# Streaming encoder, odd layer: the gate's columns, logarithm and the key norms' root move to other tiles

## The chip, the cores and the metric

The kernel runs on one core of one Trainium2 chip. The metric is the device time of one execution in microseconds (us), from the start of the program to its end; the trace comes from one profiled execution of the same program, and its span runs from the first to the last instruction. TensorE is called PE, VectorE DVE, ScalarE ACT, GpSimd POOL and SyncE SP, as the profile does.

## What is computed

One inference step of a two-layer encoder for 320 tokens (256 of a prompt, 64 of a sample; five chunks of 64), model width 1024, all in float32. Each layer is a half SwiGLU FFN, a mixer and a second half FFN. The first mixer (even) is sparse attention beside a gated linear attention, the second (odd) a gated DeltaNet. The change lies in the odd mixer. Of the reference, its input side is what matters:

```
qkv, z, a, b = _split(h @ w_in, ODD_SIZES)
...
q, k, v = _split(jax.nn.silu(conv), (C_W, C_W, C_W))
q = _l2norm(q.reshape(bsz, L, C_HEADS, C_HEAD_DIM)) * (C_HEAD_DIM ** -0.5)
k = _l2norm(k.reshape(bsz, L, C_HEADS, C_HEAD_DIM))
beta = jax.nn.sigmoid(b.astype(jnp.float32))
g = -jnp.exp(a_log.astype(jnp.float32)) * jax.nn.softplus(a.astype(jnp.float32) + dt_bias.astype(jnp.float32))
```

softplus is computed as relu(x) + ln(1 + exp(-|x|)), sigmoid as 0.5 tanh(x/2) + 0.5. From g and its running sum come the decays of every chunk; from k, beta and the decays a triangular matrix for each chunk and head, which is inverted in five doubling levels. The recurrence over the chunks follows.

## The kernel before

The five engines run hand-written programs, each in its own order, and meet at semaphores. Nothing is reordered: an instruction that waits holds up all that stands behind it on its engine. Every large product is made of three float32r matmuls (high and low parts of weights and activations).

The odd projection is a loop over 32 tiles `t` of 128 output channels: tiles 0 to 7 are keys, 8 to 15 queries, 16 to 23 values (`N_CONV` = 24 tiles that go through the short convolution), 24 to 31 the output gate z. PE, DVE, ACT and POOL each have this loop, and the work of the DeltaNet is spread over its tiles by `if t == ...` lines. In one tile:

- PE multiplies (L733 to L735, 24 matmuls of 320 columns) into one of four banks, `odd_bank(t)`, and then runs what its loop lists for the tile: at 5 `gate_columns` (L1109), at 6 and 7 `gate_rows` (L1120), at 8 and 9 `head_sums_odd` (L1135), at 9 to 13 `key_products` (L1147), from 13 on `inverse_y` (L1185), `inverse_t` (L1202) and `inverse_turn` (L1213).
- ACT copies the high part of the weights for two tiles ahead in two halves (`split_mix`, L1348, w_mix<-gu) with `silu_tanh(t - 1)` (L1684) between them, then does `halo_tap(t)` (three copies, the last one RA<-PS,cols), and then the work listed for the tile.
- DVE scales the tile (`scale`, L2312; L2316 from tile 24 on), finishes the SiLU of the tile before (`silu`, L2337), runs the convolution (`conv`: L2325 and three L2328), and then the work listed for the tile, such as `columns` (L2362), `differences` (L2369, L2378), `lower` (L2403), `scalars` (L2414, L2415), `inverse_update` (L2431), `u_turned` (L2435). From tile 25 on `gate_silu(t - 1)` (L2343) stands ahead of the inverse's steps.
- POOL makes the low part of the weights (L2642) and the masks of the inverse (L2735).

What the change touches: `gate_args` and `gate_logs` on ACT compute the gate's parts in tiles 0 and 2 (L1692 to L1700). `gate_sums` on DVE, tile 2, turns them into rows. PE transposes the rows in `gate_columns` behind tile 5, `columns` on DVE copies them out of the bank, and `gate_rows(0)` behind tile 6 waits for this copy (`cols_ready`). `gate_rows(1)` behind tile 7 waits for `differences(0)` on DVE (`row_used`) and `row_exps(0)` on ACT (L1704). The square root of the inverse key norms (`hcol`, L1785) is taken on ACT, and its only reader `scalars` makes `vcol` and `ncol` from it on DVE; these are read by `value_out` in tiles 29 to 31 and by the recurrence. ACT works with tables of functions: where a function is not in the table at hand, a table load (ACT_TABLE_LOAD) is put ahead of it. `root` at tile 0 asks for a table that holds both logarithm and exponential.

The first four tiles of inverse work behind tile 24 and after wait for one another like this: ACT's `y_out(m)` copies what PE's `inverse_y(m)` made, and PE's next `inverse_y` and `inverse_t(m)` wait for it; DVE's `inverse_update(m)` follows `inverse_t(m)`, and the next `inverse_t` waits for it.

Of the kernel before, what the change touches and what calls it, by code (L numbers as in the profile page):

```python
# [28 lines left out]
ACT = mybir.ActivationFunctionType  # L29
# [53 lines left out]
N_CONV = 24  # L83
# [32 lines left out]
def build(nc, I, O):  # L116
    with ExitStack() as ctx:
# [3 lines left out]
        def sem(name):  # L121
            return ctx.enter_context(nc.semaphore(name))
# [241 lines left out]
        def growv(i):  # L364
            return rows8[:, i, :]
# [120 lines left out]
        s = {k: sem("ev_" + k) for k in names.split()}  # L486
# [850 lines left out]
        def _(sc):  # L1337
            act_ = sc.activation
            steps = [0]

            def link(ins):

                steps[0] += 1
                ins.then_inc(act_step, 1)
                sc.wait_ge(act_step, steps[0])
# [46 lines left out]
            def root(r):  # L1392
                sc.preload_act_table_set(LN_EXP)
                sc.wait_ge(norm_sum, r + 1)
                rsqrt(rstd, bank(6, T), 1.0 / D).then_inc(norm_rstd, 1)
# [33 lines left out]
            def split_mix(n, t, halves=(0, 1)):  # L1429


                j = t % 2
                sc.wait_ge(gu_loaded[n % 2], 32 * (n // 2 + 1))
                if t < 2:

                    sc.wait_ge(lo_done, halves_before(1 if n < GU_OD else 3, 0))
                raw = gu[:, n % 2, :].rearrange("p (k c) -> p k c", k=KT)[:, :, j * P:(j + 1) * P]
                early = n >= GU_OD and t in (2, 3)
                if early and t == 3:
                    sc.wait_ge(dn_done, DN_FFN[2] + KT)  # L1440
                ago = 4 if n >= GU_OD and t in (4, 5) else 2
                for half in halves:
                    if t >= 2 and not early and half == 0:
                        sc.wait_ge(mix_half, t + 1 - ago + (0 if n < GU_OD else N_EV))
                    elif t >= 2 and not early:
                        sc.wait_ge((gu_half, gu_done)[j], n + 1 - ago // 2)
                    copy(mix_parts(n, t)[:, 0, half * 512:(half + 1) * 512].rearrange("p (k c) -> p k c", k=4),
                         raw[:, 4 * half:4 * half + 4, :]).then_inc(mix_hi, 1)
# [221 lines left out]
            def odd():  # L1670
# [16 lines left out]
                g, dt = [growv(i)[0:C_H, :] for i in range(4)], cols[0:C_H, 223:224]  # L1687

                def gate_args():

                    sc.wait_ge(small_in, 96)
                    act_(cols[0:C_H, 224:225], cols[0:C_H, 222:223], ACT.Exp)  # L1692
                    sc.wait_ge(s["g_neg"], 2)
                    link(act_(g[2], g[0], ACT.Abs, bias=dt))
                    act_(g[0], g[0], ACT.Relu, bias=dt)
                    link(act_(g[2], g[2], ACT.Exp, scale=-1.0))
                    act_(g[3], g[3], ACT.Tanh, scale=0.5)

                def gate_logs():
                    act_(g[2], g[2], ACT.Ln, bias=1.0).then_inc(s["g_ln"], 1)  # L1700

                def row_exps(half):
                    sc.wait_ge(o["row_pe"], half + 1)
                    act_(expG[:, 4 * half:4 * half + 4, :], banks(4, 4, T), ACT.Exp).then_inc(o["eg"], 1)  # L1704
# [50 lines left out]
                for t in range(N_OD):  # L1755
                    ahead = t + 2 if t >= 4 else t + 4
                    if t == 0:
                        root(NORM_OD)
                    if ahead < N_OD and t not in (2, 3):
                        split_mix(GU_OD + ahead // 2, ahead, (0,))  # L1760
                    if 1 <= t <= N_CONV:
                        silu_tanh(t - 1)
                    if ahead < N_OD and t not in (2, 3):
                        split_mix(GU_OD + ahead // 2, ahead, (1,))
                    if t == 2:
                        gate_logs()
                    if t < N_CONV:
                        halo_tap(t)
                    if t == 0:
                        gate_args()  # L1770
                    if t == 6:
                        row_exps(0)
                        square(0)
                    if t == 7:
                        row_exps(1)
                    if t == 8:
                        square(1)
                        gate_exps()
                    if 8 <= t < 13:
                        decay(t - 8)  # L1780
                    if 9 <= t < 14:
                        key_rows(t - 9)
                    if t == 11:
                        sc.wait_ge(o["recip"], 2)
                        act_(hcol[:, 0:2, :], hcol[:, 0:2, :], ACT.Sqrt).then_inc(o["rstd"], 1)  # L1785
                    if 12 <= t < 17:
                        first_u(t - 12)
                    if 13 <= t < N_CONV:
                        y_out(t - 13)
                    if t == 13:  # L1790
                        square(2)
                    if t == 17:
                        square(3)
                    if N_CONV < t:
                        gate_tanh(t - 1)
                    if t == 26:
                        sc.wait_ge(o["cs_pe"], 1)
                        copy(csr[0:72, :, :], bank(3)[0:72, 0:256].rearrange("p (a c) -> p a c", a=2)).then_inc(o["cs_evac"], 1)
                    if t == 29:
                        value_out(0)  # L1800
                        value_out(1)
                    if t == 30:
                        value_out(2)
                    if t >= N_CONV:
                        for m in (11 + 2 * (t - N_CONV), 12 + 2 * (t - N_CONV)):
                            if m < 25:
                                y_out(m)
                    if t == 31:
                        value_out(3)
                        value_out(4)  # L1810
# [85 lines left out]
        def _(ve):  # L1896
# [400 lines left out]
            def odd():  # L2297
                g = [growv(i)[0:C_H, :] for i in range(4)]
# [41 lines left out]
                def gate_silu(t):  # L2340
                    i = t - N_CONV
                    ve.wait_ge(o["zt"], 2 * i + 1)
                    stt(zT[:, i, :], cring[:, i % 4, :], 1.0, zT[:, i, :], ALU.add, ALU.mult).then_inc(o["zt"], 1)  # L2343
# [68 lines left out]
                def scalars():  # L2412
                    ve.wait_ge(o["rstd"], 1)
                    stt(by_pair(vcol), sums_by_pair(0), 0.25, by_pair(colG[:, 1, :, :]), ALU.mult, ALU.mult)  # L2414
                    stt(ncol, egc, -1.0, kcol, ALU.mult, ALU.mult).then_inc(o["rstd"], 1)  # L2415
# [22 lines left out]
                for t in range(N_OD):  # L2438
                    scale(t)
                    if t == 0:  # L2440
                        gates_scaled()
                    if 1 <= t <= N_CONV:
                        silu(t - 1)
                    if t < N_CONV:
                        conv(t)
                    if t == 2:
                        gate_sums()
                    if t == 5:
                        columns()
                    if t == 6:  # L2450
                        differences(0)
                    if t == 7:
                        differences(1)
                    if t in (8, 9):
                        head_sum(t - 8)
                    if 9 <= t < 14:
                        lower(t - 9)
                    if 10 <= t < 15:
                        first_t(t - 10)
                    if t == 12:  # L2460
                        scalars()
                    if 14 <= t < N_CONV:
                        inverse_update(t - 14)
                    if 16 <= t < N_CONV:
                        u_turned(t - 16)
                    if t in (17, 18):
                        head_sum(t - 15)
                    if 19 <= t < N_CONV:
                        queries(t - 19)
                    if t > N_CONV:  # L2470
                        gate_silu(t - 1)
                    if t >= N_CONV:
                        for m in (10 + 2 * (t - N_CONV), 11 + 2 * (t - N_CONV)):
                            if m < 25:
                                inverse_update(m)
                            if m - 2 < 4 * NCH:
                                u_turned(m - 2)
# [334 lines left out]
```

## Time and profile before

| | |
|---|---|
| median of three runs | 1461.31 us (1456.26, 1461.31, 1461.53) |
| the profiled execution's own time | 1453.42 us |
| its span | 1451.7 us, 25201 instructions |
| mean granted TensorE clock | 0.986 of full speed |
| busy: PE, DVE, ACT, POOL | 97%, 61%, 41%, 25% of the span |
| odd projection (tiles 0 to 31) | about 925 to 1134 us of the span |

Between the profiled time and the span lie 1.7 us of start and end. An engine's busy share is an average over stages; what an edit is worth is read where one engine's wait ends another's.

### The profile page before, as it was taken

Reading aid. Unit: us, or ns where it says so; the run is one execution under the profiler, and the core shown is the slowest. Engines: PE = TensorE matmul, PEld = TensorE weight load, DVE = VectorE, ACT = ScalarE, POOL = GpSimd, SP = SyncE. Lnnn points to the kernel's source line nnn. Section 1 sums busy time; section 2 is a strip of 40 time slices with the busy share of each in tenths; the row PEclk is TensorE's granted clock in tenths of the full one; section 3 lists DMA queues with packets and bytes.
Section 4 is the critical chain, followed back from the end, with each engine's and each line's share of the span. In section 5 each row is a group of like instructions: output and inputs, shape, how many; then the busy total and the mean of one; then the engine's idle time right before and its main releaser. Section 6 shows DMA issues by size and latency. Waiting matters only on the chain.

```text
span 1451.7 us, 25201 instructions
## 1 busy us (share of the span) xinstructions
PE 1409.4 (97%) x9678; PEld 1376.5 (95%) x9678; DVE 885.9 (61%) x1393; ACT 590.0 (41%) x986; POOL 367.4 (25%) x345
## 2 busy tenths in 40 slices
PE   7999999999889999999999999999999989999998
PEld 7999999999769999999999999989999779999998
DVE  5666655575876666655666655667564556666632
ACT  5333323436554333322433332657433544333322
POOL 4000024776516000022000003548665332000000
PEclk9999999999899999999999999999999999999999
DMA  7655952334312655953555764222222213555751
GB/s 190 174 154 155 273 147 69 117 119 137 111 59 61 172 144 144 237 158 88 144 145 144 198 180 114 87 60 88 86 85 64 88 59 102 159 144 144 189 155 41
DMA packets 324027, 188.21 MB, mean 130 GB/s; under 512 B 10954, under 2 KB 321352, under 8 KB 323964
## 3 DMA queue, kind: packets, MB, share of 16 engines
q1 hardware_dynamic: 322080, 183.22, 45.9%
q0 software_dynamic: 1216, 3.98, 1.0%
q8 instruction: 42, 0.69, 0.2%
q10 hardware_dynamic: 668, 0.15, 0.1%
q14 instruction: 21, 0.17, 0.0%
HBM read 183.22 MB, written 4.11 MB: 129 GB/s over the span
## 4 chain that ended last, share of the span: by engine, by line
PE 92%; DVE 4%; ACT 2%; issue 1%; DMA 0%; ACTq 0%; DVEq 0%
PE PS L628 21%; PE PS L629 21%; PE PS L630 21%; PE PS L754 2%; PE PS L756 2%; PE PS L755 2%; PE PS L733 2%; PE PS L735 2%; PE PS L734 2%; PE PS L1202 2%; PE PS L1185 2%; PE PS L706 1%; PE PS L707 1%; PE PS L708 1%; DVE RA L2328 1%
## 5 line engine op out<-in xcount | busy, mean ns | idle before, releaser
L628 PE MATMUL PS<-h_hi,w_parts 128*128 128x320 f32 x1408 | 437.4, 311 | 5.3 <-issue 2.8
L629 PE MATMUL PS<-h_lo,w_parts 128*128 128x320 f32 x1408 | 435.9, 310 | 0.0
L630 PE MATMUL PS<-h_hi,w_parts 128*128 128x320 f32 x1408 | 435.8, 310 | 0.0
L628 PEld LDWEIGHTS PS<-h_hi,w_parts 128*128 128x128 f32 x1408 | 265.1, 188 | 6.6 <-issue 5.1
L629 PEld LDWEIGHTS PS<-h_lo,w_parts 128*128 128x128 f32 x1408 | 265.1, 188 | 0.3
L630 PEld LDWEIGHTS PS<-h_hi,w_parts 128*128 128x128 f32 x1408 | 265.0, 188 | 0.0
L1348 ACT ACTIVATE w_parts<-gu 128x1024 fp32r<-128x1024 f32 x176 | 176.6, 1050 | 162.2 <-PE PS L630 156.7
L628 PE MATMUL PS<-act_hi,w_parts 128*128 128x320 f32 x704 | 217.7, 309 | 0.0
L630 PE MATMUL PS<-act_hi,w_parts 128*128 128x320 f32 x704 | 217.5, 309 | 0.0
L629 PE MATMUL PS<-act_lo,w_parts 128*128 128x320 f32 x704 | 217.5, 309 | 0.0
L1912 DVE TENSOR_TENSOR w_parts<-gu,w_parts 128x1024 fp32r<-128x1024 f32 x176 | 209.1, 1230 | 4.0 <-ACT w_parts L1348 3.9
L2642 POOL TENSOR_TENSOR w_mix<-gu,w_mix 128x512 fp32r<-128x512 f32 x116 | 151.8, 1320 | 103.7 <-ACT w_mix L1348 103.5
L1348 ACT ACTIVATE w_parts<-dn 128x1408 fp32r<-128x1408 f32 x64 | 84.8, 1373 | 183.5 <-PE PS L630 183.5
L629 PEld LDWEIGHTS PS<-act_lo,w_parts 128*128 128x128 f32 x704 | 132.2, 188 | 0.0
L628 PEld LDWEIGHTS PS<-act_hi,w_parts 128*128 128x128 f32 x704 | 132.2, 188 | 0.0
L630 PEld LDWEIGHTS PS<-act_hi,w_parts 128*128 128x128 f32 x704 | 132.2, 188 | 0.0
L2630 POOL TENSOR_TENSOR RB<-xT 128x320 f32<-128x320 f32 x5 | 3.6, 719 | 497.8 <-DVE xT L1956 469.9
L1460 ACT ACTIVATE rs<-rs 128x320 f32<-128x320 f32 x88 | 41.6, 472 | 201.4 <-DVE rs L1937 201.4
L1912 DVE TENSOR_TENSOR w_parts<-dn,w_parts 128x1408 fp32r<-128x1408 f32 x64 | 118.8, 1897 | 7.2 <-ACT w_parts L1348 7.1
L1943 DVE TENSOR_TENSOR rs<-rs,PS 128x320 f32<-128x320 f32 x88 | 42.9, 488 | 129.4 <-PE PS L630 129.1
L1348 ACT ACTIVATE w_mix<-gu 128x512 fp32r<-128x512 f32 x116 | 72.3, 631 | 118.1 <-PE PS L735 61.2
L1952 DVE TENSOR_TENSOR rs<-PS,RB 128x320 f32<-128x320 f32 x32 | 15.7, 491 | 137.7 <-PE PS L630 137.7
(380 smaller groups left out, 2335.1 us busy)
## 6 DMA issues: line engine op xcount, KB each, us to landing
gu<-in_ffn_w_gate SPq DMA_DIRECT2D x88, 512.0 KB, 4.0
gu<-in_ffn_w_up SPq DMA_DIRECT2D x88, 512.0 KB, 5.2
dn<-in_ffn_w_down SPq DMA_DIRECT2D x32, 1408.0 KB, 7.1
gu<-in_od_w_in SPq DMA_DIRECT2D x32, 512.0 KB, 5.0
gu<-in_ev_w_in SPq DMA_DIRECT2D x26, 512.0 KB, 4.7
dn<-in_ev_w_out SPq DMA_DIRECT2D x4, 1024.0 KB, 5.0
dn<-in_od_w_out SPq DMA_DIRECT2D x4, 1024.0 KB, 5.3
RB<-bias_rows POOLq DMA_DIRECT2D x2, 576.0 KB, 6.3
```

The costliest lines, as they stand in the source:

```text
L628: mm(out, w_hi, hi, start=first, stop=False)
L629: mm(out, w_hi, lo, start=False, stop=False)
L630: return mm(out, w_lo, hi, start=False, stop=last)
L733: mm(out, w_hi, h_hi[:, k, :], start=(k == 0), stop=False)
L734: mm(out, w_hi, h_lo[:, k, :], start=False, stop=False)
L735: ins = mm(out, w_lo, h_hi[:, k, :], start=False, stop=(k == KT - 1))
L754: mm(out, w_hi, h_hi[:, k, :], start=(k == 0), stop=False)
L1348: return act_(out, in_, ACT.Copy, scale=scale)
L1460: act_(tanh_g[:, slot, :], gated[:, slot, :], ACT.Tanh, scale=0.5).then_inc(tanh_done, 1)
L1912: tt(w_parts[:, slot, 1, w], raw[:, slot, w], w_parts[:, slot, 0, w].bitcast(F32), ALU.subtract)\
L1943: tt(gated[:, slot, :], gated[:, slot, :], bank(2 * slot + 1, T), ALU.mult).then_inc(act_done, 1)
L2642: po.tensor_tensor(mix_parts(n, t)[:, 1, w].rearrange("p (k c) -> p k c", k=4), raw[:, 4 * half:4 * half + 4, :], mix_parts(n, t)[:, 0, w] ...
```

## The change

Three edits, all in the odd layer. On ACT the logarithm of the gate follows its exponential in tile 0, ahead of the hyperbolic tangent, and `gate_logs` in tile 2 is gone. On ACT and DVE the root of the key norms and `scalars` move from tiles 11 and 12 to tiles 24 and 25. On DVE `columns` stands at tile 4 instead of tile 5. PE's, POOL's and SP's programs stay as they are.

```
                     link(act_(g[2], g[2], ACT.Exp, scale=-1.0))
-                    act_(g[3], g[3], ACT.Tanh, scale=0.5)
-
-                def gate_logs():
-                    act_(g[2], g[2], ACT.Ln, bias=1.0).then_inc(s["g_ln"], 1)
+                    act_(g[2], g[2], ACT.Ln, bias=1.0)
+                    act_(g[3], g[3], ACT.Tanh, scale=0.5).then_inc(s["g_ln"], 1)
...
-                    if t == 2:
-                        gate_logs()
...
-                    if t == 11:
+                    if t == N_CONV:
                         sc.wait_ge(o["recip"], 2)
                         act_(hcol[:, 0:2, :], hcol[:, 0:2, :], ACT.Sqrt).then_inc(o["rstd"], 1)
...
-                    if t == 5:
+                    if t == 4:
                         columns()
...
-                    if t == 12:
-                        scalars()
...
+                    if t == N_CONV + 1:
+                        scalars()
```

What this makes of ACT's program at tiles 0 to 2, first before, from the exponential to the first conv copy of tile 2 (8x320 rows are the gate, w_mix rows the weights, L1684 the tanh of a tile):

```order
L1696 ACTIVATE RB<-RB 8x320
L1697 ACT_TABLE_LOAD
L1697 ACTIVATE RB<-RB 8x320
L1348 ACTIVATE w_mix<-gu 128x512
...
L1684 ACTIVATE PS<-RA 128x5x64
L1700 ACT_TABLE_LOAD
L1700 ACTIVATE RB<-RB 8x320
L1348 ACTIVATE PS<-PS 128x3x3
L1348 ACTIVATE PS<-cols 128x3
L1348 ACTIVATE RA<-PS,cols 128x320
L1684 ACT_TABLE_LOAD
```

and now:

```order
L1696 ACTIVATE RB<-RB 8x320
L1697 ACTIVATE RB<-RB 8x320
L1698 ACT_TABLE_LOAD
L1698 ACTIVATE RB<-RB 8x320
L1348 ACTIVATE w_mix<-gu 128x512
...
L1684 ACTIVATE PS<-RA 128x5x64
L1348 ACTIVATE PS<-PS 128x3x3
L1348 ACTIVATE PS<-cols 128x3
L1348 ACTIVATE RA<-PS,cols 128x320
```

The logarithm (L1697 now) needs no load of its own; two of the three loads are gone, and the halo copies of tile 2 follow the tanh at once.

DVE's program from the scaling of tile 4 on, before (L2312 scale, L2337 silu, L2325 and L2328 conv, L2362 the gate columns):

```order
L2312 TENSOR_TENSOR PS<-PS,RB 128x5x64
L2337 SCALAR_TENSOR_TENSOR RB<-PS,RA 128x5x64
L2325 COPY RB<-PS 128x6
L2328 SCALAR_TENSOR_TENSOR RA<-PS,cols,RA 128x320 x3
L2312 TENSOR_TENSOR PS<-PS,RB 128x5x64
L2337 SCALAR_TENSOR_TENSOR RB<-PS,RA 128x5x64
L2325 COPY RB<-PS 128x6
L2328 SCALAR_TENSOR_TENSOR RA<-PS,cols,RA 128x320 x3
L2362 COPY RB<-PS 64x40 x2
```

and now, where the same lines are four lower:

```order
L2308 TENSOR_TENSOR PS<-PS,RB 128x5x64
L2333 SCALAR_TENSOR_TENSOR RB<-PS,RA 128x5x64
L2321 COPY RB<-PS 128x6
L2324 SCALAR_TENSOR_TENSOR RA<-PS,cols,RA 128x320 x3
L2358 COPY RB<-PS 64x40 x2
L2308 TENSOR_TENSOR PS<-PS,RB 128x5x64
L2333 SCALAR_TENSOR_TENSOR RB<-PS,RA 128x5x64
```

The copy stands ahead of the scaling, SiLU and convolution of tile 5.

ACT's program behind tile 24's tanh (L1684), before (dn rows are `y_out`, L1752 is `gate_tanh`):

```order
L1684 ACTIVATE PS<-RA 128x5x64
L1348 ACTIVATE w_mix<-gu 128x512
L1348 ACTIVATE dn<-PS 128x512 x2
L1348 ACTIVATE w_mix<-gu 128x512 x2
L1752 ACTIVATE RA<-RB 128x320
```

and now (L1781 is the root, L1750 `gate_tanh`):

```order
L1684 ACTIVATE PS<-RA 128x5x64
L1348 ACTIVATE w_mix<-gu 128x512
L1781 ACT_TABLE_LOAD
L1781 ACTIVATE RB<-RB 128x20
L1348 ACTIVATE dn<-PS 128x512 x2
L1348 ACTIVATE w_mix<-gu 128x512 x2
L1750 ACT_TABLE_LOAD
L1750 ACTIVATE RA<-RB 128x320
```

The root and its table load stand ahead of `y_out(11)`, and the load back to the tanh's table ahead of `gate_tanh(24)`. On DVE `scalars` now stands between `gate_silu(24)` and `inverse_update(12)`:

```order
L2312 TENSOR_TENSOR RB<-PS,RB 128x320
L2339 SCALAR_TENSOR_TENSOR RB<-RA,RB 128x320
L2410 SCALAR_TENSOR_TENSOR RB<-RB 128x20
L2411 SCALAR_TENSOR_TENSOR RB<-RB 128x20
L2427 TENSOR_TENSOR RA<-RA,PS 128x512
```

The 128x20 rows are new in this place; before, the 128x512 row followed the 128x320 row at once.

## Rows read from the trace of the kernel before

**Rows 1.** The page's chain of work that ended last, share by engine.

```profile
PE 92%; DVE 4%; ACT 2%; issue 1%; DMA 0%; ACTq 0%; DVEq 0%
```

**Rows 2.** PE's waits, 920 to 1135 us: waiter, releaser, us, times, longest.

```profile
PE PS L1120 <- DVE RB L2362: 2.7, 1, 2.7
PE PS L1147 <- DVE RB L2403: 1.4, 1, 1.4
...
PE PS L733 <- POOL w_mix L2642: 0.5, 2, 0.3
```

**Rows 3.** Groups of ACT, 925 to 1140 us: busy us, mean ns, idle before.

```profile
L1684 ACT ACT_TABLE_LOAD x2 | 2.6, 1283 | 0.0
```

**Rows 4.** Timeline of DVE, tiles 5 and 6: start us, us, instruction.

```profile
954.59 0.39 DVE L2362 COPY RB<-PS 64x40 f32<-64x40 f32 x2
...
956.38 1.71 DVE L2328 SCALAR_TENSOR_TENSOR RA<-PS,cols,RA 128x320 f32<-128x320 f32 x3
...
959.04 1.55 DVE L2378 TENSOR_TENSOR RB<-PS,RB 128x640 f32<-128x640 f32 x2
```

**Rows 5.** Timeline of PE, behind tiles 5 to 8.

```profile
947.24 0.49 PE L1109 MATMUL PS<-ident,RB 8*64 8x8 f32 x10
...
955.02 2.61 PE L1120 MATMUL PS<-RB,ident 8*128 8x320 f32 x8 [2.75 <-DVE RB L2362]
...
962.61 2.42 PE L1120 MATMUL PS<-RB,ident 8*128 8x320 f32 x8
...
968.57 2.42 PE L1135 MATMUL PS<-ones,rs 128*128 128x1 f32 x20
```

**Rows 6.** Windows: busy us of PE, PEld, DVE, ACT, POOL; granted clock; DMA.

```profile
956.00:964.00 8.00, 8.00 (x35) 6.56 (x34) 4.29 (x10) 4.84 (x9) 2.84 (x3) 0.79 0.29 103
968.00:976.00 8.00, 8.00 (x51) 7.91 (x50) 3.19 (x8) 4.97 (x13) 3.16 (x3) 0.79 0.20 70
```

**Rows 7.** Timeline of ACT, tiles 11 and 12.

```profile
991.74 1.28 ACT L1785 ACT_TABLE_LOAD   x1
...
993.16 0.61 ACT L1348 ACTIVATE w_mix<-gu 128x512 fp32r<-128x512 f32 x1
```

**Rows 8.** Timeline of DVE, tiles 11 to 13.

```profile
988.29 0.49 DVE L2312 TENSOR_TENSOR PS<-PS,RB 128x320 f32<-128x320 f32 x1
...
989.54 0.17 DVE L2325 COPY RB<-PS 128x6 f32<-128x6 f32 x1 [0.37 <-ACT RA L1348]
...
993.76 0.49 DVE L2312 TENSOR_TENSOR PS<-PS,RB 128x320 f32<-128x320 f32 x1
...
996.69 0.17 DVE L2325 COPY RB<-PS 128x6 f32<-128x6 f32 x1 [0.64 <-ACT RA L1348]
...
998.41 1.12 DVE L2403 SCALAR_TENSOR_TENSOR RB<-PS,RB 128x128 f32<-128x128 f32 x4
...
1000.40 1.24 DVE L2414 SCALAR_TENSOR_TENSOR RB<-RB 128x20 f32<-128x20 f32 x1
```

**Rows 9.** Timelines of ACT, PE, DVE and POOL, tiles 24 and 25.

```profile
1075.31 0.60 ACT L1348 ACTIVATE dn<-PS 128x512 f32<-128x512 f32 x1 [0.20 <-PE PS L1185]
...
1076.44 1.06 PE L1185 MATMUL PS<-RB 128*128 128x128 f32 x8
...
1082.97 0.45 ACT L1752 ACTIVATE RA<-RB 128x320 f32<-128x320 f32 x1
...
1083.46 1.30 DVE L2343 SCALAR_TENSOR_TENSOR RB<-RA,RB 128x320 f32<-128x320 f32 x1 [0.59 <-ACT RA L1752]
...
1084.37 2.77 POOL L2735 TENSOR_TENSOR RB<-RB 128x512 f32<-128x512 f32 x2
...
1084.69 0.67 DVE L2431 TENSOR_TENSOR RA<-RA,PS 128x512 f32<-128x512 f32 x1
...
1085.51 1.13 PE L1202 MATMUL PS<-RA,dn 128*128 128x128 f32 x8
```

**Rows 10.** Timeline of POOL, a weights' low part for tile 10.

```profile
967.78 1.29 POOL L2642 TENSOR_TENSOR w_mix<-gu,w_mix 128x512 fp32r<-128x512 f32 x1 [3.04 <-ACT w_mix L1348]
```

## Prediction

> **What bounds the kernel now.** I read the chain of work that ended last first: 92% of the span is PE, so only what makes PE wait, or slows it, is worth anything [rows 1]. Then the waits of PE in the odd projection, where all three edits lie. Two stand out: 2.7 us once, `gate_rows(0)` for the copy of the gate's columns, and 1.4 us once, `key_products(4)` for `lower(3)`; two short waits for weights' low parts sum to 0.5 us [rows 2]. The timelines show what is behind the long ones, and the windows what PE's clock did beside them. The reader is to see that PE is full almost everywhere else, so an engine that gets time back gives nothing unless it ended one of these waits, and that a stall put elsewhere costs in full.
>
> **The logarithm.** It moves from tile 2 to tile 0, behind the exponential with which it shares a table. One load disappears in tile 2, and the load back to the tanh's table behind it too; each takes 1.28 us [rows 3]. The second of these was hidden, since ACT then waited for DVE anyway. In tile 0 ACT becomes later by the logarithm's own half microsecond, in tile 2 it is earlier by the load: about 1.25 us net for the chain ACT halo copies, DVE convolution, ACT tanh, which from there to tile 6 runs behind PE and hands its delay on. So all of DVE's convolutions in tiles 2 to 6 are 1.25 us earlier. PE itself doesn't wait for them in these tiles (four banks), but for what stands behind them: the columns.
>
> **The columns.** Before, the copy begins at 954.59, behind tile 5's convolution [rows 4]. From there to the end of the next tile's convolution, 956.38 + 1.71 = 958.09, it is 3.4 us, the pace of a tile here, which ACT's halo copies set. So one tile sooner and 1.25 us earlier it begins at 949.9 and is done at 950.3. What it reads, PE's `gate_columns`, ended at 947.7 [rows 5]: DVE doesn't wait, with 2.2 us to spare. That is the cover of this edit; without it DVE would stand in front of tile 5's scaling. The copy's 0.39 us lies in DVE's wait for the halo copies. PE stopped at 955.02 - 2.75 = 952.27; without the 0.5 us of waits for low parts (ACT's copies of these weights stand in the same chain and come 1.25 us earlier) it is ready at 951.8, after the copy. The 2.75 us are gone. `gate_rows(0)` then takes 2.42 us, as the second one does [rows 5], to 954.2.
>
> Behind the stall the granted clock was 0.79 over 8 us [rows 6], which is 1.7 us of full-speed time; at full speed tile 7 takes as long as tile 8, 968.57 - 965.03 = 3.54 us, so PE ends it at 957.7.
>
> What is late next: `gate_rows(1)` needs `differences(0)`. Its DVE work starts behind tile 6's convolution, before at 958.09, now at 956.8. ACT's pass over the gate's rows also stands ahead of it: before, PE's end at 957.63 and the first large difference at 959.04 were 1.4 us apart [rows 4, 5], and from ACT's end of the halo copies, 955.1 now, this gives 956.5, in time. Before, the differences ended at 960.59, now 1.65 us behind 956.8: 958.5. So a new wait of 0.8 us arises, too short to compare with the 2.75. `gate_rows(1)` starts at 958.5 instead of 962.61 [rows 5]: **-4.1 us**. Of the 5 us that the stall, the short waits and the clock cost, the new wait keeps the rest. Tile 8 and `head_sums_odd(0)` follow with the same lead, as `differences(1)` is earlier by as much.
>
> **The root out of tile 11.** Its load begins at 991.74 and the next instruction at 993.16, 1.42 us in all; the load back for tile 12's tanh costs 1.28 us more [rows 7, 3]. Without both, ACT waits for DVE's scaling of tile 12, which ran at 993.76 already. In tile 11 the convolution's first copy starts 1.25 us after the scaling (988.29 to 989.54); so now 995.0 instead of 996.69, 1.7 us earlier, and `lower(3)` from 998.41 to 996.7 [rows 8]. It ends at 997.8. PE stood ready 1.4 us before the old end of 999.53, at 998.1 [rows 2, 8]; the wait goes, with 0.3 us to spare: **-1.4 us**. `scalars` leaves DVE here too (1.24 us the first of its two instructions [rows 8]); no wait of PE hangs on it.
>
> **The root into tile 24.** ACT gets free 0.20 us before `y_out(11)` at 1075.31; with 1.42 us for load and root, `y_out(11)` starts at 1076.5 and ends at 1077.1, and PE's `inverse_y(12)`, before at 1076.44, is 0.65 us late [rows 9]. In tile 25 the tanh (1082.97) is later by this and by its load, 1.28 us: 1084.9, ready at 1085.4. DVE's `gate_silu(24)` waits for it. Before, this 128x320 instruction took 1.30 us beside POOL's low part; the same masks that POOL then began at 1084.37, now 1085.0, are in its way: the first ends at 1086.3, so I let `gate_silu` end at 1086.6. Then `scalars`: where POOL ran, its first instruction took 1.24 us [rows 8]; with the second, 1.35. At 1087.95 `inverse_update(12)` starts (before 1084.69), takes 0.67 us, and PE's `inverse_t(13)` starts at 1088.65 instead of 1085.51 [rows 9]: **+3.1 us**, the 0.65 included. From below: if POOL is never in the way, `gate_silu` takes 0.5, `scalars` 0.35: 1.4 us. From above, POOL's two masks end at 1087.8 and with an update behind them 3.3. I take the upper part, as the masks stand exactly there. Later tiles hand nothing on: they wait for PE.
>
> The Trainium skill has a rule on this lock (SBUF — State Buffer, Who interferes with whom): a DVE instruction with two SBUF inputs and a POOL one exclude each other, and the later one blocks fully. The 1.24 us for 20 columns agree with it.
>
> **Sum:** -4.1 - 1.4 + 3.1 = -2.4 us, with the bounds of the late side -4.1 to -2.2. Against the profiled execution's own 1453.42 us that is 1451.0. The runs' median lies 7.9 us above that execution, so I take the same difference from the median: 1461.3 - 2.4 = **1458.9 us**, -0.16%. The three runs and the profiled one spread over 8 us, more than the change; what a measurement of this kernel can tell from no change is about 0.5%, 7.3 us.
>
> **Rivals.** (a) *The clock decides.* Two stretches of 8 us have clock 0.79, that is between the chip's levels of 2.4 and 1.2 GHz; the one at 968 follows `head_sums_odd(0)`, 20 matmuls of one column, and no stall [rows 5, 6]. Each costs 1.7 us. Shifted by 4 us, a stretch behind the head sums (there are four of them) may come or go, and the new idle time ahead of `inverse_t(13)`, some 1.8 us, may bring one, as 2.75 us did. One fewer gives -4.1, two fewer -5.8, one more -0.7. The Trainium skill (TensorE: Matmul & The Clock Gate, Part 1) says that idle is what throttles and activity what releases; a stall near 2 us lies where these rows don't decide.
>
> (b) *The table loads cost more in their new place.* If ACT stood longer at each load, `y_out(11)` and the tanh would both be later. For it: nothing in the rows, as load and root were through in 1.42 us [rows 7]. Against: that row. If each cost its 1.28 us once more, +2.6: the sum is +0.2, 1461.5. The Trainium skill has such a rule (ScalarE: Activation LUTs, What ACT_TABLE_LOAD costs): some 1.38 us of draining beside 1.28 us of load; by it the sum would be +0.4, and this case's trace agrees with the 1.28 alone.
>
> (c) *The front's lead is given back: slower than before.* PE would run 4 us nearer to POOL's low parts and the weight loads from tile 8 on; if these set the pace, PE waits there what it won. Then only -1.4 or nothing stands against +3.1: +1.7 to +3.1 us, 1463.0 to 1464.4. It decides once PE waits over 2.4 us in tiles 8 to 13. Against: POOL idled 3.04 us ahead of tile 10's low part, waiting for ACT, which waited for PE [rows 10], and PE's waits name no DMA there [rows 2].
>
> (d) *The columns don't end the stall.* If DVE's tile 4 were later than I work out, or the new wait ahead of `gate_rows(1)` longer, the front gives 1 to 2.5 us instead of 4.1: about 0, 1461.
>
> **Chances.** Forecast (-2 to -4 us) 0.5; (a) with fewer low stretches 0.17, with one more 0.1; (b) 0.07; (c) 0.05; (d) 0.11. For the likeliest case alone, 1456 to 1460. All cases lie between -6 and +3; with the 5.3 us by which the runs shown differ, the range is 1452 to 1464. None of the cases reaches 7.3 us by itself; the runs' spread on top of (a) gives faster 0.14, on top of (c) slower 0.04; within 0.5% 0.82.
>
> **What the changed profile would show.** Right: two table loads fewer on ACT; PE's wait at `gate_rows(0)` gone and one of under 1.5 us at `gate_rows(1)`; clock at 1.0 there; no wait at `key_products(4)`; waits at `inverse_y(12)` (0.6) and `inverse_t(13)` (1.5 to 2), with `scalars`' first instruction over 1 us; PE's recurrence starting 2 to 4 us earlier. Wrong: a long wait at another line in tiles 7 to 13, or DVE idle ahead of the columns; a low clock behind tile 25; or a late wait so short that POOL wasn't in the way.

## The result

| | before | after |
|---|---|---|
| median of 13 runs each | 1455.80 us (1453.20 to 1461.53) | 1449.54 us (1445.49 to 1454.36) |
| ratio, 95% interval | 1 | 0.9952 [0.9936, 0.9967] |
| the profiled execution's own time | 1453.42 us | 1449.76 us |
| its span and mean granted clock | 1451.7 us, 0.986 | 1448.0 us, 0.987 |

The change makes the kernel 0.48% faster, just inside the 0.5% that I had taken for no change. The forecast was 1458.9 us, 0.16% faster. So the sign was right, while the time lies 9.4 us lower than forecast and outside the range of 1452 to 1464.

The page of the changed kernel, busy time and chain by engine; PE's share of the chain rose from 92% [rows 1] to 94%, as DVE and ACT each lost a point:

```profile
span 1448.0 us, 25199 instructions
...
PE 1408.2 (97%) x9678; PEld 1375.7 (95%) x9678; DVE 885.9 (61%) x1393; ACT 587.7 (41%) x984; POOL 368.0 (25%) x345
...
PE 94%; DVE 3%; ACT 1%; issue 1%; DMA 0%; POOL 0%; SPq 0%; DVEq 0%; ACTq 0%
```

PE's waits from 920 to 1135 us in the changed kernel, to be held against [rows 2]:

```profile
PE PS L1185 <- issue: 2.1, 3, 0.9
PE PS L1267 <- issue: 1.9, 1, 1.9
PE PS L1280 <- ACT RB L1348: 0.5, 1, 0.5
PE PS L1202 <- DVE RA L2427: 0.4, 1, 0.4
```

Both long waits, L1120 and L1147, are gone, and so are the short ones for POOL's low parts. L1267 and L1280 are no new waits: they are the recurrence's start, which stood behind 1135 us before. At `inverse_y` (L1185) the kernel before had one wait:

```profile
PE PS L1185 <- issue: 0.6, 1, 0.6
```

So two more at `inverse_y` are new, and one at `inverse_t` (L1202).

The front, on PE and then on DVE (start, length; answers to [rows 4, 5, 8]):

```profile
951.30 2.55 PE L1120 MATMUL PS<-RB,ident 8*128 8x320 f32 x8
...
958.88 2.42 PE L1120 MATMUL PS<-RB,ident 8*128 8x320 f32 x8
...
964.84 2.37 PE L1135 MATMUL PS<-ones,rs 128*128 128x1 f32 x20
```

```profile
949.89 0.39 DVE L2358 COPY RB<-PS 64x40 f32<-64x40 f32 x2
...
992.96 1.12 DVE L2399 SCALAR_TENSOR_TENSOR RB<-PS,RB 128x128 f32<-128x128 f32 x4
```

The columns are copied at 949.89, 1.4 us before PE asks for them, and `gate_rows(0)` starts 3.72 us earlier than before. `gate_rows(1)` starts 3.73 us earlier, with no wait in front of it. `lower(3)` on DVE is 5.45 us earlier than its 998.41.

The clock behind `gate_rows(0)` and behind the head sums (windows: busy us of PE, PEld, DVE, ACT, POOL; granted clock; DMA), answering to [rows 6]:

```profile
944.00:956.00 12.00, 12.00 (x73) 10.52 (x72) 9.56 (x24) 7.95 (x22) 7.62 (x6) 0.89 0.20 56
...
952.00:960.00 8.00, 8.00 (x35) 6.62 (x34) 6.39 (x14) 5.86 (x14) 4.39 (x5) 0.79 0.42 131
964.00:972.00 8.00, 8.00 (x50) 7.92 (x50) 3.46 (x9) 5.24 (x13) 3.15 (x3) 0.79 0.24 85
```

Both low stretches are still there, moved along with the work; ahead of the first of them PE was busy throughout (12.00 of 12 us).

The late side, tiles 24 and 25, on ACT, DVE, POOL and PE (answers to [rows 9]):

```profile
1069.67 1.28 ACT L1781 ACT_TABLE_LOAD   x1
1070.97 0.22 ACT L1781 ACTIVATE RB<-RB 128x20 f32<-128x20 f32 x1
1071.09 0.58 ACT L1348 ACTIVATE dn<-PS 128x512 f32<-128x512 f32 x1
...
1078.49 1.28 ACT L1750 ACT_TABLE_LOAD   x1
1079.79 0.47 ACT L1750 ACTIVATE RA<-RB 128x320 f32<-128x320 f32 x1
1080.16 0.58 ACT L1348 ACTIVATE dn<-PS 128x512 f32<-128x512 f32 x1
```

```profile
1080.29 1.11 DVE L2339 SCALAR_TENSOR_TENSOR RB<-RA,RB 128x320 f32<-128x320 f32 x1 [2.01 <-ACT RA L1750]
1081.32 0.17 DVE L2410 SCALAR_TENSOR_TENSOR RB<-RB 128x20 f32<-128x20 f32 x1
1081.42 0.17 DVE L2411 SCALAR_TENSOR_TENSOR RB<-RB 128x20 f32<-128x20 f32 x1
1081.50 0.68 DVE L2427 TENSOR_TENSOR RA<-RA,PS 128x512 f32<-128x512 f32 x1
```

```profile
1079.78 1.27 POOL L2731 TENSOR_TENSOR RB<-RB 128x512 f32<-128x512 f32 x1
1082.05 1.27 POOL L2731 TENSOR_TENSOR RB<-RB 128x512 f32<-128x512 f32 x1 [1.00 <-PE PS L1185]
```

```profile
1071.77 1.13 PE L1185 MATMUL PS<-RB 128*128 128x128 f32 x8 [0.62 <-issue]
...
1080.84 1.13 PE L1185 MATMUL PS<-RB 128*128 128x128 f32 x8 [0.87 <-issue]
...
1082.33 1.13 PE L1202 MATMUL PS<-RA,dn 128*128 128x128 f32 x8 [0.36 <-DVE RA L2427]
```

Both table loads delay an `y_out`, and each `y_out` delays the `inverse_y` that follows it on PE. "Issue" in the bracket means that the profile names no releaser; the ends of the two `y_out`, 1071.67 and 1080.74, stand 0.1 us ahead of the two `inverse_y`.

Where the 3.7 us of this pair of executions went, from the start of the same PE instruction in both:

| PE instruction | before | after | shift |
|---|---|---|---|
| a matmul of tile 6 (both waits for low parts gone) | 950.25 | 949.45 | -0.80 |
| `gate_rows(0)` | 955.02 | 951.30 | -3.72 |
| `key_products(4)` | 999.58 | 994.29 | -5.28 |
| the first `inverse_y` behind the low clock near 1030 | 1041.08 | 1035.60 | -5.48 |
| `inverse_y(12)` | 1076.44 | 1071.77 | -4.67 |
| `inverse_y(14)` | 1084.40 | 1080.84 | -3.56 |
| `inverse_t(13)` | 1085.51 | 1082.33 | -3.18 |
| last PE instruction's end | 1447.56 | 1443.84 | -3.72 |

So front -3.7, root out -1.56, root in +2.3, and about -0.7 where the clock was low in both: -0.2 near 1030, and -0.5 in the recurrence, where the granted clock from 1172 to 1184 was 0.72 before and 0.86 now. That the clock made these last two is read from where they arise; no run separates it.

### The profile page after: what moved, and what is told of

The parts are those of the page before. It is cut to its first block, busy times and chain, and to the rows that moved or that the text cites. A ratio compares the mean times of both kernels' runs of the same rounds, so it can differ in the third digit from the quotient of the medians.

```text
span 1448.0 us, 25199 instructions
## 1 busy us (share of the span) xinstructions
PE 1408.2 (97%) x9678; PEld 1375.7 (95%) x9678; DVE 885.9 (61%) x1393; ACT 587.7 (41%) x984; POOL 368.0 (25%) x345
## 4 chain that ended last, share of the span: by engine, by line
PE 94%; DVE 3%; ACT 1%; issue 1%; DMA 0%; POOL 0%; SPq 0%; DVEq 0%; ACTq 0%
PE PS L628 21%; PE PS L629 21%; PE PS L630 21%; PE PS L733 3%; PE PS L734 3%; PE PS L735 3%; PE PS L754 2%; PE PS L756 2%; PE PS L755 2%; PE PS L1202 2%; PE PS L1185 1%; PE PS L706 1%; PE PS L707 1%; PE PS L708 1%; DVE h_lo L1920 1%
```

## The experiments

Every run below was timed beside the kernel before, both on one chip. Two columns in the table at the end need a word ahead. Runs of one program differ by some 10 us, and they differ along the mean granted clock that each run lists: a straight line common to all 226 runs that list it gives 0.83 us per 0.001 of clock, and leaves 1.1 us of scatter. "At one clock" is a kernel's mean put to 0.987 by this line, against the kernel before that ran beside it; each such number has about 0.4 us of statistical doubt. It is an inference, not a row of a trace: the line takes a low stretch of the clock to cost the same wherever it falls, and a row further down shows one that cost less.

**The front and the root apart.** `front_only` has the first and the third edit of the diff, `root_only` the second (the notes behind #, here and below, are not in the code):

```
-                    if t == 11:            # root_only
+                    if t == N_CONV:        # root_only; scalars() to tile 25 with it
                         sc.wait_ge(o["recip"], 2)
...
-                    if t == 5:             # front_only; logarithm in tile 0 with it
+                    if t == 4:             # front_only
                         columns()
```

> The logarithm and the columns as in the change, the root left in tile 11. Theory A (the sum of the waits, as the two traces have them): the front gains 3.7 us and the wait of 1.4 us ahead of the last key products stays, so the profile's recurrence starts 3.5 to 4 us earlier than before, and the median lies about 3.7 us (0.25%) below that of before. Theory B (the change keeps TensorE's clock up in most executions, and that gives half of the 6 us): this kernel already shows a mean granted clock 0.002 above that of before over its runs and gains 5 us or more.

> Only the root and scalars move to tiles 24 and 25. Theory A: the wait of 1.4 us in tile 13 goes, 2.4 us come at inverse_y(12), inverse_y(14) and inverse_t(13), so +0.8 us net, not to be told from before (within 0.2%). Theory B: without the front no gain of the clock, the same. Rival: the root's move is worth more than its waits, since later stalls shrink with it; then it is 1 us or more faster.

Measured: `front_only` 1451.98 us, ratio 0.9946 [0.9929, 0.9964], at one clock -4.2 us; `root_only` 1453.32 us, ratio 0.9974 [0.9953, 0.9995], at one clock -0.8 us. The mean clocks were 0.9865 and 0.9874, against 0.9840 for the kernel before beside them. By its median (5.1 us below) and its clock `front_only` thus met the mark set for theory B, at one clock that of theory A. `root_only` went past the 0.2% expected of it and had a higher clock still, without the front. PE's waits, 920 to 1135 us, of `front_only`:

```profile
PE PS L1147 <- DVE RB L2399: 1.4, 1, 1.4
PE PS L1185 <- issue: 0.6, 1, 0.6
```

and of `root_only`:

```profile
PE PS L1120 <- DVE RB L2362: 2.7, 1, 2.7
PE PS L1185 <- issue: 2.1, 3, 0.9
PE PS L733 <- POOL w_mix L2642: 0.5, 2, 0.3
PE PS L1202 <- DVE RA L2431: 0.4, 1, 0.4
```

Each edit makes and ends its own waits only. At one clock the front alone is worth as much as the whole change. For the root the trace of `root_only` says -1.6 at `key_products(4)` and +2.3 in tiles 24 and 25, about +0.7; the runs say -0.8, give or take 0.5. That gap of 1.5 us I can't close.

**The root in ACT's idle time.** `root_late` is the changed kernel with the root behind both `y_out` of tile 24, and the tanh's table asked for right behind it:

```
                             y_out(m)
+                    if t == N_CONV:
+                        sc.wait_ge(o["recip"], 2)
+                        act_(hcol[:, 0:2, :], hcol[:, 0:2, :], ACT.Sqrt).then_inc(o["rstd"], 1)
+                        sc.preload_act_table_set("exp_and_others")
```

> The changed kernel with the root behind the two copies of the inverse in tile 24 instead of ahead of them, and the load back to the tanh's table at once behind it, where ScalarE idled 2.5 us. If the late cost is only that the two loads stand ahead of y_out(11) and gate_tanh(24), it falls from 2.4 us to under 0.6 us, and this kernel is about 2 us (0.13%) faster than the changed one, 5.5 us below before in the profile's terms. If scalars on VectorE in tile 25 are a part of the cost, some 0.3 us of it stays at inverse_t(13).

Measured: 1449.27 us, ratio 0.9948 [0.9927, 0.9969], at one clock -5.4 us, where the changed kernel beside it had -3.8. ACT, DVE and PE of `root_late`:

```profile
1071.07 1.28 ACT L1803 ACT_TABLE_LOAD   x1
1072.36 0.22 ACT L1803 ACTIVATE RB<-RB 128x20 f32<-128x20 f32 x1
1072.60 1.28 ACT L1804 ACT_TABLE_LOAD   x1
1073.90 0.63 ACT L1348 ACTIVATE w_mix<-gu 128x512 fp32r<-128x512 f32 x1
```

```profile
1076.38 1.30 DVE L2340 SCALAR_TENSOR_TENSOR RB<-RA,RB 128x320 f32<-128x320 f32 x1 [0.59 <-ACT RA L1750]
1077.61 1.24 DVE L2411 SCALAR_TENSOR_TENSOR RB<-RB 128x20 f32<-128x20 f32 x1
```

```profile
1079.69 1.13 PE L1202 MATMUL PS<-RA,dn 128*128 128x128 f32 x8 [1.31 <-DVE RA L2428]
```

The loads cost nothing where ACT idles, and the late side costs 1.3 us instead of 2.3, though not the 0.3 to 0.6 us that I had expected. Now PE and POOL are in time, POOL's second mask stands beside the `scalars`, and the first of these takes 1.24 us. This is the collision that I had forecast for the changed kernel; there the load delayed `inverse_y(14)`, the mask waited 1.00 us for it, and the `scalars` slipped through in 0.34.

**Both hidden.** `both_hidden` also takes the `scalars` behind the inverse's steps of tile 25, and asks for the square root's table early in the recurrence:

```
+                    if n_ == 0:
+                        sc.preload_act_table_set("sqrt_and_others")
...
+                    if t == N_CONV + 1:
+                        scalars()          # now behind the inverse's loop
```

> The kernel with the root behind tile 24's copies, with scalars moved to the end of VectorE's tile 25, where VectorE idled 2.7 us, and with the load of the root's table for the recurrence put right behind the recurrence's first copy, where ScalarE idled 2.1 us. If the rest of the late cost (1.3 us at inverse_t(13)) is scalars waiting for POOL, it goes; the load on the recurrence's chain (1.28 us at 1141 before) goes too if it was exposed. Then the profile ends 1.3 + 1.3 us earlier than the kernel with the root late alone, and at one granted clock the runs lie 8 us below before. If the load was hidden, 1.3 us less.

Measured: 1446.36 us, ratio 0.9942 [0.9924, 0.9961], at one clock -6.5 us. PE's waits in its profile, 920 to 1135 us, and the two rows that matter on PE and DVE:

```profile
...
PE PS L1120 <- DVE RB L2377: 1.0, 1, 1.0
PE PS L1185 <- issue: 0.6, 1, 0.6
...
```

```profile
950.38 2.41 PE L1120 MATMUL PS<-RB,ident 8*128 8x320 f32 x8
...
957.50 2.41 PE L1120 MATMUL PS<-RB,ident 8*128 8x320 f32 x8 [1.00 <-DVE RB L2377]
```

```profile
1081.08 0.18 DVE L2413 SCALAR_TENSOR_TENSOR RB<-RB 128x20 f32<-128x20 f32 x1
```

The late side is free: `inverse_t(13)` has no wait, and the one wait at `inverse_y` is that of the kernel before. And here stands the wait at `gate_rows(1)` that I had forecast and not found: 7.12 us from one `gate_rows` to the next with a wait of 1.00, against 7.58 without one in the changed kernel's first profile. What differs is the clock between them, in `both_hidden`:

```profile
952.00:956.00 4.00, 4.00 (x25) 3.48 (x25) 3.19 (x9) 3.50 (x7) 1.94 (x2) 1.00 0.84 253
956.00:964.00 8.00, 7.00 (x41) 5.71 (x40) 6.41 (x14) 4.92 (x11) 3.78 (x3) 1.00 0.42 128
```

So behind the missing stall a low clock costs only 0.46 us, as the other 1.0 are DVE's anyway. Loading the root's table early in the recurrence brought nothing that the traces show: from the recurrence's first L1267 to its last L1280 on PE it was 35.4 us in the two executions with the early load, and 35.0 to 36.7 in six without. So of the two expectations at one clock, 8 us below before or 1.3 less, the second held.

**Logarithm and columns apart.** `ln_only` is the first edit, `col_only` the third.

> The logarithm alone, the columns and the root as before. By the waits of the chain: everything in tiles 2 to 6 on ScalarE and VectorE is 1.25 us earlier, so the columns' copy ends at about 953.7 and PE, ready at 951.8, still waits, 1.5 to 2 us; gate_rows(1) then starts 2 to 2.7 us earlier than before. If instead the logarithm is worth nothing without the columns, the shift is under 1 us. At one granted clock the runs lie 2 to 2.5 us below before.

> The columns alone, the logarithm and the root as before. The copy, behind tile 4's convolution at 951.2, is done 0.7 us ahead of PE at 952.3, so the wait of 2.75 us is gone by this edit alone; gate_rows(1) then waits for the differences at about 959.8, a lead of 2.8 us and a wait of 1.5 to 2 us ahead of it. If the two front edits add up, ln_only and col_only together give over 5 us; if they share the same wait, each gives 2 to 3 us and both together 3.7.

Measured: `ln_only` 1457.85 us, ratio 1.0015 [0.9998, 1.0031], at one clock -0.9 us; `col_only` 1453.13 us, ratio 0.9989 [0.9972, 1.0006], at one clock -2.3 us. The stall in `ln_only`, on DVE and PE:

```profile
956.79 0.39 DVE L2358 COPY RB<-PS 64x40 f32<-64x40 f32 x2
...
957.24 3.31 PE L1120 MATMUL PS<-RB,ident 8*128 8x320 f32 x6 [2.39 <-DVE RB L2358]
```

and the clock behind it in the same execution:

```profile
956.00:964.00 8.00, 6.76 (x17) 4.74 (x18) 4.92 (x13) 3.92 (x7) 2.31 (x2) 0.60 0.42 131
```

The L1120 row ends with its window, at six of the eight matmuls. `ln_only` ran 3.4 us late in this stretch, from a low clock near 421, in the even layer. Against that, its copy is 1.2 us earlier than before, which is the edit's size as forecast (1.25). The rest of the expectation missed: the wait shrank from 2.75 to 2.39 only and not to under 2, as PE lost its short waits too, and with the low clock behind it `gate_rows(1)`, at 966.52, was no earlier even with the 3.4 us taken off; at one clock the runs gave 0.9 us and not 2 to 2.5. The columns alone end the stall in `col_only`, which ran 1.3 us behind before at `gate_columns` and 1.5 us ahead of it at `gate_rows(0)`. The wait expected ahead of its `gate_rows(1)` is absent; the clock there was low (0.59 from 956 to 960). Together the edits gave -4.2, apart -3.2; with 0.5 us of doubt on each this is no proof of more than a sum.

**The same programs again.** `after_again`, `after_third`, `before_again` and `before_third` are the two kernels unchanged, `both_hidden_again` the best one.

> The changed kernel once more, on the same chip as the others. Theory A: the median 3 to 4 us below before, and its runs with a lower granted clock are the longer ones, as with before, with the same mean clock for both within 0.001. Theory B: 6 us or more below before again, and a mean granted clock at least 0.002 above.

> The kernel before against itself. It tells how far two sets of some ten runs of one program differ by the granted clock alone: if the 2 to 3 us by which the changed kernel's median beat the sum of its waits are the draw, this ratio too strays by up to 0.2% from 1, and the profile shows low stretches of the clock of another number or length at 377, 957, 971, 1029, 1138 and 1176 us.

> The changed kernel once more, beside the kernel before and its copy on one chip, for the clock alone. So far its runs had a mean granted clock of 0.9879 (13 runs) and 0.9850 (12 runs), the kernel before 0.9840 and 0.9858. If the clock is only drawn anew in each run and the change doesn't touch it, these runs stand within 0.001 of the copy of before run here, and the time is lower by 4.2 us (0.29%) at the same clock and by 3.4 to 5 us in the medians. If the missing stall in the odd projection raises the clock for good, they stand 0.002 or more above and 5.5 to 6.5 us below.

> The kernel before under another name: ratio 1 within 0.0015, mean clock within 0.001 of that of the kernel before in the same call (two sets of the same program). What these two differ by is what a comparison of such sets can't tell from a change.

> The changed kernel with the root and its loads in ACT's idle time and the scalars behind tile 25's inverse steps, once more. At equal clock it was 6.5 us below the kernel before: again 6 to 7 at equal clock, 2 to 2.5 below the changed kernel run here. Its mean clock was 0.9888 in 12 runs; by the view that the clock is only drawn it falls back to 0.985 to 0.986 and the ratio is 0.9955, by the view that the missing stall raises it, it stays at 0.988 or more and the ratio is 0.994.

| kernel | runs | median, us | ratio to before | mean clock | at one clock |
|---|---|---|---|---|---|
| after (first) | 13 | 1449.54 | 0.9952 [0.9936, 0.9967] | 0.9879 | |
| after_again | 12 | 1454.24 | 0.9971 [0.9954, 0.9989] | 0.9850 | -3.8 |
| after_third | 9 | 1448.28 | 0.9949 [0.9928, 0.9970] | 0.9881 | -4.8 |
| before_again | 12 | 1456.69 | 1.0001 [0.9983, 1.0019] | 0.9845 | -0.6 |
| before_third | 12 | 1457.68 | 1.0002 [0.9984, 1.0019] | 0.9837 | -0.3 |
| both_hidden | 12 | 1446.36 | 0.9942 [0.9924, 0.9961] | 0.9888 | -6.5 |
| both_hidden_again | 12 | 1450.95 | 0.9943 [0.9924, 0.9962] | 0.9855 | -7.0 |
| kernel before: beside the experiments on three chips, and its two copies | 114 | 1456.2 | | 0.9848 | 0 |
| kernel after, all | 34 | 1449.5 | | 0.9869 | -4.2 |

The copies of the kernel before stayed within 0.0002 of ratio 1, as expected; the clock of `before_third` was 0.0012 below that of the set beside it, a little more than expected. `after_again` was 2.8 us below before with a clock 0.0010 above, as theory A had it; `after_third` 7.5 us below with 0.0032 above, more than either view.

The first two sets of the changed kernel differ by 4.7 us in the median: more than the change, for one program. At equal clock the difference holds: the runs at 0.987 have a mean of 1454.8 before (11 runs) and 1450.6 after (5), those at 0.989 have 1452.9 (15) and 1448.2 (11).

What such a difference looks like in one program is seen in `before_again`, whose span was 1456.0 us against 1451.7. Its windows near 421 and 1212 us, where the first profile had no low clock:

```profile
421.00:433.00 12.00, 10.77 (x46) 9.64 (x44) 6.12 (x7) 4.37 (x8) 0.00 (x0) 0.57 0.01 2
1212.00:1220.00 8.00, 6.95 (x36) 6.57 (x37) 6.71 (x10) 6.64 (x11) 1.55 (x2) 0.79 0.05 13
```

Nothing in the code differs. The Trainium skill (TensorE: Matmul & The Clock Gate, Part 1) says that one kernel counts another number of slowly clocked matmuls from run to run; these rows agree.

Is the clock only drawn, or did the change raise it? The expectations had set two views against each other. Over all sets the changed kernel's mean is 0.9869 (standard error 0.0006) against 0.9848 (0.0003): 0.0021 higher, some 1.7 us. But sets of one kernel differ by more than these errors: 0.9850 in `after_again`, 0.9881 in `after_third`, and 0.9837 to 0.9858 in the sets of before. The five profiled executions with the stall (before, `before_again`, `before_third`, `root_only`, `ln_only`) have a low clock behind `gate_rows(0)` each time; of the eight without it, three have none: `both_hidden`, `after_again` and `after_third`. The last one's rows:

```profile
950.53 2.42 PE L1120 MATMUL PS<-RB,ident 8*128 8x320 f32 x8
...
957.64 2.42 PE L1120 MATMUL PS<-RB,ident 8*128 8x320 f32 x8 [0.99 <-DVE RB L2374]
```

That speaks for a real gain of clock, but `root_only`, which keeps the stall, had 0.9874, and `both_hidden_again` fell to 0.9855, as the view of the mere draw asked. The traces don't decide it either. From `gate_rows(0)` to `key_products(4)`, the 1.56 us of the root set aside, the 13 executions took either 44.2 to 44.6 us or, with more of a low clock, 46.0 to 46.3: the longer time in three of the five with the stall and in three of the eight without. So a gain of clock is possible, but neither it nor its size is shown. `both_hidden` beats the kernel before on both chips, by 6.5 and 7.0 us at one clock, and beside `after_third` it is 2.2 us below the changed kernel.

## Why the prediction was right and wrong, step by step

The result misses the forecast by 9.4 us. It splits, against the 13 runs of before, into 5.5 us of base, 1.8 us of sum (-4.2 at one clock for -2.4), and a remainder of 2.1 us, which I put down to the clock; these 13 runs list none.

- **The step that failed: "the same difference from the median, 1461.3".** The profiled execution's own time had stood 7.9 us below that median, and I took the median for the kernel's time. Two of the three runs lay at the upper end of what this program does: 13 runs gave 1455.8, 114 others 1456.2. In the 47 runs of the kernel before and `before_again` on one chip, those of over 1461 us had a granted clock of 0.980 or 0.981, the four shortest (1451.1 to 1452.8) 0.989 to 0.991. The profile's 1453.42 at 0.986 was nearer to the truth. I had seen the 8 us between runs, but left the base alone, and the range took in only part of them: its lower case, -6 from 1461.3, less the 5.3 us that I named, is 1450.0 and not 1452.
- **The front: forecast -4.1, measured -3.7.** The copy was forecast at 949.9 and stood at 949.89; the stall went. "Clock at 1.0 behind" did not hold in the first profile (0.79), where the forecast wait of 0.8 us was absent for that reason; in `both_hidden`, `after_again` and `after_third` clock 1.00 and a wait of 1.0 stood together. The 0.4 us missing are the 0.46 between these cases.
- **The root out: forecast -1.4, measured -1.56.** The wait at `key_products(4)` is gone.
- **The root in: forecast +3.1, measured +2.3.** `inverse_y(12)` lost 0.8 (forecast 0.65). The mis-sized term is the `scalars`: 1.35 forecast, 0.34 taken. I had let POOL's masks run on, and had missed that the second table load, by way of `y_out`, holds up `inverse_y(14)` (by 1.1) and with it the second mask. `root_late` shows the 1.24 us as soon as that delay is gone. So the step that put the `scalars` beside a mask failed, and the sign of being wrong that the prediction named came true: a wait at `inverse_t(13)` too short, 0.36 us, for POOL to have been in the way.
- **The sum: forecast -2.4; -3.7 between the first two profiles, -4.2 at one clock.** The three terms add up to -3.0 in the trace, and the rest of the -3.7 arises where the clock was low. At one clock 1.2 us are left that no row accounts for; they stay open, as does the like gap of `root_only`.
- **Rival (a), the clock decides,** had 0.17 with fewer low stretches: -4.1 with one fewer, -5.8 with two. The medians' -6.3 lies nearest to it, but only 2.1 of the 3.3 us between them and the trace's sum fall to the clock, and in the first pair both low stretches of this part were still there. So it is right in part at most.
- **Rival (b), dearer table loads,** is wrong here: load at 1069.67, next instruction at 1070.97. The Trainium skill (ScalarE: Activation LUTs, What ACT_TABLE_LOAD costs) adds some 1.38 us of draining; the trace has 1.28 and 0.02 behind it. What made the loads dear was who stood behind them.
- **Rival (c), the lead given back:** no wait at POOL or weights appears in tiles 8 to 13, and the -5.3 of `key_products(4)` is -5.5 at the `inverse_y` ahead of `inverse_y(12)` (1074.22 and 1068.76). **Rival (d)** fell with the row at 949.89.

## What to carry to other kernels

Where runs of one program spread more than the change, take the base from many runs, or compare at equal granted clock; three runs are no base. When a table load or a short side task moves, look for idle time of its engine behind the outputs that PE needs next, and ask for the table right there: that turned +2.3 us into +1.3, and moving the small reader out of POOL's way turned the rest into nothing. Before pricing a collision of two engines, see whether the same move also delays the other one.

## What the runs showed of the hardware

- One program's time went along its mean granted clock: 0.980 to 0.991 in 47 runs of the kernel before on one chip, 1462.1 to 1451.1 us.
- The clock fell to 0.79 over 8 us behind `gate_rows(0)` also where PE had not been idle ahead of it. In the changed kernel PE was busy 12.00 of 12 us from 944 to 956. The Trainium skill (TensorE: Matmul & The Clock Gate, Part 1) names idle as what throttles; this row differs from it, and the row decides here. What PE did before was eight transposes of 8 rows, and ahead of the second low stretch 20 matmuls of one column. Behind the same transposes the clock stayed at 1.00 in three executions, so whether they are the cause is open.
- A 128x20 instruction on DVE took 0.17 us alone and 1.24 us beside POOL's 128x512.
